# Eleven unread products taken out ahead of tile 0's turns, and two weight loads ordered behind tile 0's gathered rows

### What does this kernel compute?

```python
def hierarchical_moe(xt, w_group, b_group, w_fine, b_fine, w_gate, w_up, w_down):
    nt = xt.shape[0]
    coarse = (xt @ w_group + b_group).astype(jnp.float32)
    p_group = jax.nn.softmax(coarse, axis=-1)
    g_sel = jnp.argmax(coarse, axis=-1)
    ...
    top_p, top_i = lax.top_k(jax.nn.softmax(fine_sel, axis=-1), TOP_K_FINE)
    top_p = top_p / top_p.sum(axis=-1, keepdims=True)
    ...
    hg = jnp.einsum('nd,edf->nef', xt, w_gate)
    hu = jnp.einsum('nd,edf->nef', xt, w_up)
    act = jax.nn.silu(hg) * hu * gates[:, :, None]
    return jnp.einsum('nef,efd->nd', act, w_down)
```

### What does the change do?

TensorE no longer makes the eleven unread products (b = 3, so into bank 3) between the table of gates and the turns of tile 0. The queue of loads waits for tile 0's gathered rows to have landed before it issues the two down pieces of expert 1; all later weight loads stand behind these two in the same queue.

```diff
@@ -536,6 +536,7 @@
             store_x2(TILES, 0)
 
 
+            sp.wait_ge(x_gathered[0], 16)
             for q in range(GU, PIECES):
                 load_piece(1, q)
             with sp.Fori(2, NE) as j:
@@ -1331,7 +1332,6 @@
             table(tokens_in_ready, bank[:, 7, 2 * PLANNED:3 * PLANNED], 2, 3).then_inc(tokens_done, 1)
             idle_products(6, 3)
             table(gates_in_ready, bank[:, 7, 0:2 * PLANNED], 0, 2).then_inc(gates_done, 1)
-            idle_products(11, 3)
 
 
             def turn_tokens(u, k, arrived):
```

### What did one profiled run look like?

The page is one execution under the profiler, slowest core; times in us unless marked ns, Lnnn a source line. Parts: engine busy times, 40 slices in busy tenths (PEclk is TensorE's granted clock), DMA queues, the critical chain, the costliest instruction groups (busy, mean ns, idle before and its releaser), DMA issues. The chain is left out here.

```text
span 778.0 us, 13323 instructions
## 1 busy us (share of the span) xinstructions
PE 696.9 (90%) x3942; PEld 595.6 (77%) x3943; DVE 449.3 (58%) x652; ACT 316.3 (41%) x547; POOL 160.9 (21%) x190
## 2 busy tenths in 40 slices
PE   3899998979999999999999988799999999999930
PEld 2899987569879879878888857678788877877820
DVE  4531166376376376576442568667876686786315
ACT  5422134233253244333322130356765575675214
POOL 1130000001002002120000001124344434433314
PEclk9999999979999999999999997899999999999975
DMA  9621030001001011128723301559997799986248
GB/s 275 135 60 55 28 117 28 28 0 29 28 27 28 28 43 39 55 99 309 243 109 122 123 30 54 192 172 299 299 314 250 244 266 285 297 269 199 56 107 356
DMA packets 62090, 110.76 MB, mean 142 GB/s; under 512 B 21330, under 2 KB 37986, under 8 KB 62036
## 3 DMA queue, kind: packets, MB, share of 16 engines
q1 hardware_dynamic: 54420, 93.32, 35.3%
q0 software_dynamic: 7632, 16.93, 10.0%
HBM read 95.15 MB, written 27.00 MB: 157 GB/s over the span
## 5 line engine op out<-in xcount | busy, mean ns | idle before, releaser
L1021 PE MATMUL banks<-b_xTh,b_wl 128*128 128x344 f32 x432 | 141.7, 328 | 5.3 <-DVE b_xTl L1428 4.9
L1021 PE MATMUL banks<-b_xTl,b_wh 128*128 128x344 f32 x432 | 138.7, 321 | 0.0
L1021 PE MATMUL banks<-b_xTh,b_wh 128*128 128x344 f32 x432 | 138.7, 321 | 0.0
L1021 PE MATMUL banks<-b_eh,b_xgl 128*128 (+1 forms) x208 | 84.4, 406 | 7.3 <-DVE b_el L1716 5.2
L1021 PE MATMUL banks<-b_w_block,b_mix_h 128*128 128x512 f32 (+1 forms) x288 | 90.1, 394 | 0.0
L1021 PEld LDWEIGHTS banks<-b_xTh,b_wl 128*128 128x128 f32 x432 | 82.0, 190 | 8.1 <-issue 7.5
L1021 PE MATMUL banks<-b_eh,b_xgh 128*128 (+1 forms) x208 | 82.0, 394 | 0.0
L1021 PEld LDWEIGHTS banks<-b_xTl,b_wh 128*128 128x128 f32 x432 | 81.9, 190 | 0.0
L1021 PEld LDWEIGHTS banks<-b_xTh,b_wh 128*128 128x128 f32 x432 | 81.9, 190 | 0.0
L1021 PE MATMUL banks<-b_el,b_xgh 128*128 (+1 forms) x208 | 81.8, 393 | 0.0
L665 POOL DMA_INDIRECT sum_rows<-b_mixedT,b_sum_i x25 | 51.1, 2045 | 131.4 <-DVE b_mixedT L1920 118.7
(11 more groups left out here) (302 smaller groups left out, 1275.7 us busy)
## 6 DMA issues: line engine op xcount, KB each, us to landing
b_w_raw<-in_w_gate_dram SPq DMA_DIRECT2D x32, 512.0 KB, 7.3
b_w_raw<-in_w_up_dram SPq DMA_DIRECT2D x16, 512.0 KB, 8.2
b_junk<-in_w_up_dram SPq DMA_DIRECT2D x16, 512.0 KB, 6.2
b_gf<-in_w_down_dram SPq DMA_DIRECT2D x16, 512.0 KB, 5.7
b_mixedT<-in_w_down_dram SPq DMA_DIRECT2D x16, 512.0 KB, 6.8
b_w_raw<-in_w_in_dram SPq DMA_DIRECT2D x14, 512.0 KB, 4.0
b_x<-in_x_prompt_dram SPq DMA_DIRECT2D x8, 512.0 KB, 3.9
sum_rows<-b_x SPq DMA_DIRECT2D x8, 512.0 KB, 2.6
```

The source lines that it names most:

```text
L1021: mm = pe.matmul(out, lhs[:, c, 0:n], rhs(c), start=c == 0 and x == 0, stop=c == chunks - 1 and x == 2)
```

### What were the times without the change?

| | before |
|---|---|
| time, median of 3 runs | 779.27 us (778.58 to 780.29) |
| the profiled execution's own time | 780.04 us |
| its span | 778.0 us |
| mean granted clock of TensorE | 0.961 |
| TensorE busy (matmul) | 696.9 us, 90% |
| VectorE busy | 449.3 us, 58% |
| ScalarE busy | 316.3 us, 41% |
| moved by DMA | 110.76 MB |

### What was predicted before the run?

The bound was taken as a serial chain: table of gates, tile 0's turns, their split, first expert products. An earlier start of 3.7 us, partly given back by the clock, left 2.2: 779.3 - 2.2 = 777.1 us, range 775.2 to 779.5.

### Faster or slower?

About level: a run takes 0.36% less time than it did.

| | before | changed |
|---|---|---|
| time, median | 779.31 us (777.76 to 782.6, 20 runs) | 776.74 us (774.61 to 778.84, 20 runs) |
| ratio, 95% interval | | 0.9964 (0.9955 to 0.9973) |
| profiled execution, its own time | 780.04 us | 776.68 us |
| its span | 778.0 us | 774.6 us |
| mean granted clock of TensorE | 0.961 | 0.961 |

The ratio makes 779.3 x 0.0036 = 2.8 us (2.1 to 3.5) off. The two profiled spans differ by 3.4 us; they are single executions.

A forecast was written before the change was run, and what follows sets the result against it.

The forecast's parts named there:

- the eleven unread products stood in the serial chain: Between table of gates and tile 0's turns: without the products, turns start at about 485.3 us, 3.7 us earlier.
- The order of the two down loads: Expert 1's two down loads, held back until 484.8 us: read past 499, gather 0 not slowed, so this moves nothing.
- The clock was said to give back part of the start: Tile 0's turns and 24 products: about 1.0 us and 1.6 us lost at the lower clock, ending near 495.2.
- VectorE's chain to tile 0's hidden rows: VectorE's work from the split to tile 0's hidden rows (498.95 us): moves earlier by the whole 3 us.
- The strongest way to a slower end: Tile 0's 24 products all at low clock: 11.2 us, kernel ends near 780.9; slower by over 0.2% given 0.11.
- From there TensorE is busy to the end and keeps it: From the second tile's products to the kernel's end: the gain reaching them, taken as 2.2 us, is kept.
- the 2.2 us as the sum: At the second tile's products: 1.5 to 3 us of the earlier start arrives, taken as 2.2 us.

### Why was the prediction right, and the one step that failed?

The prediction was 777.1 us, with a range of 775.2 to 779.5; the measured median is 776.74 us, 2.8 us (2.1 to 3.5) less than before where 2.2 were forecast.

**The main cause: the eleven unread products stood in the serial chain** from the table of gates over the turns of tile 0 (the eight transposes of its gathered rows) to its first products. This was forecast and holds: taking them out is what gave the 2.8 us. Tile 0's rows were in place at 484.8 us in both kernels, and the turns began at 489.00 with the products and at 485.38 without them, right behind the table. With the products taken out alone, and the loads left as they were, the kernel took 0.9959 of the time before (0.9941 to 0.9977), as much less as with the whole change. With 22 products in place of 11 it took 1.004 (1.0026 to 1.0054).

**The order of the two down loads was said to move nothing.** With the wait for the gathered rows put in alone the ratio was 0.9999 (0.9977 to 1.002), and in its trace no engine waited for the loads. What the order seems to change lies off the chain: tile 1's gather took 3.9 us to land in the changed kernel and 4.1 with the wait alone, and 4.5 to 5.8 us in three traces with the down loads beside it (5.8 in the kernel before), but its rows are turned only from 495.3 us on. The Trainium skill, in "DMA: Bandwidth & Descriptors", section "SWDGE vs HWDGE vs iDMA", says that transfers issued by GpSimd and plain ones issued by SyncE or ScalarE feed different queues of the same DMA engines, which go round between them; by that the loads slow a gather that runs at the same time, and these numbers agree.

**The clock was said to give back part of the start.** The forecast had the eight turns lose 1.0 us at the lower level (a granted clock of 0.50), the clock rise about 3 us later, the 24 gate and up products of tile 0 lose 1.6 us and end near 495.2. In the trace the turns took 1.97 us in place of 1.04, the clock rose at about 491.6 in place of 487.9, the products took 7.3 us in place of 5.6 and ended at 495.28. VectorE's chain to tile 0's hidden rows moved by 2.9 us (forecast 3), and the second tile's first product by 2.0 us (499.23 in place of 501.24; forecast 2.2), because VectorE then waited 0.77 us for ScalarE's part of tile 1's rows. The strongest way to a slower end, a clock low through all 24 products, did not come about. Its 11.2 us for them were twice 5.6; at 0.43 us apiece, as measured at the lower level, they would take 10.3. The 0.9 us that its end near 780.9 takes off for VectorE's earlier chain stand in no row.

**The step that failed: "From there TensorE is busy to the end and keeps it", with the 2.2 us as the sum.** That the gain is kept is right: from the third tile's turns to the last scattered sum both kernels take 239 us. But the sum stopped one tile too early. Before, TensorE's wait at the second tile (3.5 us, of which it worked 0.44) was followed by a fall of the clock at 501.5, and the second tile's 24 products took 7.15 us; in the changed kernel's trace the clock stayed at full speed there and they took 5.6 us. That is another 1.6 us, and makes 3.6 us at the third tile's turns. The kernel before with that wait filled by seven unread products, and nothing else changed, kept the clock up and took 0.9983 of the time (0.9968 to 0.9999), so this part has a price of its own. It does not come in every execution: with the products taken out alone the clock fell at 499.4 us in the profiled one, the turns of the third tile came 1.5 us earlier behind the start of the table than before, and its span was 776.2 us against 774.6. The measured 2.8 us lie between the 2.0 us without this part and the 3.6 us with it. That a sum without it came out so near the median is in part luck.

How many of the timed runs have the fall is not shown, as no trace of the others was kept, but their clocks fit it. The twenty runs of the changed kernel fall into two groups by mean granted clock, which do not overlap in time either: nine at 0.953 or 0.954 took 777.0 to 778.8 us, eleven at 0.956 to 0.961 took 774.6 to 776.8, and the medians are 1.7 us apart. The twelve runs with the products alone taken out part likewise, five and seven. The profiled execution without the fall is one of the higher clock (0.961, 776.68 us), the one with it one of the lower (0.954, 778.33 us). The two traces also differ in the clock elsewhere: from 462 to 472 us it was low throughout in the second, and in the first for 3.4 us only. So the groups do not prove that the fall makes the difference.

The Trainium skill, in "TensorE: Matmul & The Clock Gate", section "What's actually happening", says that the window by which TensorE's activity is judged runs freely and is not reset when a kernel starts, so that the point of the change varies from run to run. The traces agree that it varies: in the kernel before, the clock rose at 487.9 us, during the eleven products, and with the wait for the gathered rows put in alone it rose at 490.9, when the same products were done; TensorE's instructions are the same in both. The section puts the variation at half a microsecond either way; these two rises lie 3.0 us apart.

### What carries over to other kernels?

Unread products that are to keep the clock up belong where TensorE waits anyway. In this kernel eleven of them stood in the chain while its input had landed 4.2 us earlier, and cost more than the clock gave back (2.8 us gained without them); seven in a stretch in which TensorE waited for VectorE were a gain (1.3 us, 0.1 to 2.5). When work in front of a loop moves, follow the chain past the first stage, to the point from which both kernels run alike, and read the granted clock behind each idle stretch on the way. Where a change is worth 2 to 3 us, one execution's clock can move the span by 1.6 us, so the ratio over many runs decides, and the traces only tell where to look.

### What did the runs show of the hardware that had not been expected?

- In the kernel before the clock was at the lower level from about 477.6 to 487.9 us, some 10 us, although TensorE is counted as busy all that time. It fell 1.5 us after TensorE had taken up work again, behind a wait of 3.1 us for VectorE:

```profile
476.10 2.64 PE L1327 MATMUL banks<-b_payload,b_row_hot 128*128 128x34 f32 x18 [3.08 <-DVE b_payload L1849]
```

```profile
477.00:478.00 1.00, 1.00 (x10) 1.00 (x9) 0.00 (x0) 0.00 (x0) 0.00 (x0) 0.82 0.00 0
```

- The same instructions on TensorE met the rise at 487.9 us in the kernel before and at 490.9 with the wait put in alone; the eleven products took 3.99 us in the first and 5.04 in the second.
- The fall at the second tile lasted 3.4 us in the kernel before (501.5 to 505.0) and twice as long with 22 unread products (502.1 to 508.9), though TensorE had the second tile's products to do from 503.4 on; these took 7.15 and 8.17 us. Windows with the 22 products:

```profile
502.00:503.00 1.00, 0.32 (x2) 0.03 (x1) 1.00 (x2) 0.45 (x2) 0.87 (x1) 0.54 1.01 369
...
508.00:509.00 1.00, 1.00 (x4) 0.79 (x3) 0.00 (x0) 0.00 (x0) 0.00 (x0) 0.54 0.87 283
```
